# The division of each attention unit stands one step later in the order of a macaron layer on eight cores

### Which function is being tuned?

```python
def na_latent(q, k, v, ck, cv, rel_bias):            # 8 heads of 64
    nb_logits = einsum(q, k_neighbours) * scale + bias
    ctx_logits = einsum(q, ck) * scale
    p = softmax_f32(concatenate([nb_logits, ctx_logits], axis=-1))
    return einsum(p_nb, v_blk) + einsum(p_ctx, cv)

def swa_latent(q, k, v, ck, cv, sink):               # 8 heads, 2 key heads
    band_logits = where(mask, einsum(q, k_band) * scale, NEG_INF)
    ctx_logits = einsum(q, ck) * scale
    p = softmax_f32(concatenate([band_logits, ctx_logits, sink], axis=-1))
    return einsum(p_band, v_band) + einsum(p_ctx, cv)
```

### What does the change do?

Before, the division of a unit is put into the plan in the iteration after that of its last PV. Now it goes to a second list with the number of that iteration and is put into the plan one iteration later. In the neighbourhood attention, where exponentials go in pairs at odd steps, that puts it behind the next pair of exponentials instead of before it; in the sliding window attention behind two steps' exponentials instead of one. What is still in the second list when the row of steps ends is put out there. The loads of weights that GpSimd starts at a division, and no operation itself, move with it.

```diff
-    steps, units, biased, bands, steps_end, ended = [], [], [], [0], {}, []
+    steps, units, biased, bands, steps_end, ended, copied = [], [], [], [0], {}, [], []
...
         if s.no in FILL:
             fillers(FILL[s.no])
+        if copied and copied[0][1] <= s.no - 1:
+            plan.append(("div", copied.pop(0)[0]))
         if ended:
-            plan.append(("div", ended.pop(0)))
+            copied.append((ended.pop(0), s.no))
         while (s.br == 1 or s.no % 2) and done <= i - LOOK[queue[done].br]:
             values_step(queue[done])
             done += 1
         if 0 < i and queue[i - 1].kind == "band":
             plan.append(("mask", queue[i - 1]))
+    plan += [("div", u) for u, _ in copied]
     while done < len(queue):
         if ended:
             plan.append(("div", ended.pop(0)))
```

### What does the profiler show before the change?

One profiled execution on the slowest core, in us unless ns is written; L12 is line 12 of the kernel. 1 busy time (PEld: TensorE's weight loads), 2 busy tenths in 40 slices (PEclk: granted clock), 3 DMA queues, 4 the chain that ended last, 5 costly groups with the idle time before them and its releaser, 6 DMA issues.

```text
span 1840.5 us, 30274 instructions; the slowest of 8 cores (1835.1 to 1840.5 us)
## 1 busy us (share of the span) xinstructions
PE 1767.4 (96%) x9978; PEld 812.4 (44%) x9978; DVE 1133.5 (62%) x1619; ACT 643.5 (35%) x950; POOL 249.3 (14%) x252
## 2 busy tenths in 40 slices
PE   1999999999999999999999999999999999999997
PEld 0434444444444444555434444444444444444444
DVE  1456666666664755677873444468766666666577
ACT  2562111111114756777993222255411111111155
POOL 2000000000003200226661000041100000000050
PEclk9999999999999999999999999999999999999999
DMA  9934423442412655252216101351031110111114
GB/s 191 219 72 66 68 45 53 81 81 46 70 24 103 134 120 101 42 116 68 70 47 126 35 18 35 80 127 46 1 69 35 31 28 15 33 35 35 35 49 181
DMA packets 24245, 130.24 MB, mean 71 GB/s; under 512 B 2720, under 2 KB 6560, under 8 KB 14624
## 3 DMA queue, kind: packets, MB, share of 16 engines
q0 software_dynamic: 14112, 83.02, 25.9%
q1 hardware_dynamic: 9984, 45.29, 7.0%
HBM read 178.67 MB, written 23.59 MB: 110 GB/s over the span
## 4 chain that ended last, share of the span: by engine, by line
PE 87%; DVE 3%; ACT 3%; DMA 3%; issue 3%; POOL 0%; DVEq 0%; ACTq 0%; SPq 0%; POOLq 0%
PE ps L749 38%; PE ps L690 21%; PE ps L767 20%; PE ps L920 4%; PE ps L873 2%; DMA ada_two<-w_ada 2%; DVE tmpn L1162 1%; ACT hT L1015 1%; DVE xT L1157 1%; PE ps L735 1%; DMA wslot<-f1w 1%; ACT sqb L1054 0%; ACT sqb L994 0%; DVE xT L1187 0%; PE ps L817 0%
## 5 line engine op out<-in xcount | busy, mean ns | idle before, releaser
L749 PE MATMUL ps<-hT,wslot 128*128 128x512 bf16 x3520 | 824.0, 379 | 5.4 <-ACT hT L1015 5.3
L1187 DVE SCALAR_TENSOR_TENSOR xT<-ps,scal,xT 128x512 f32<-128x512 f32 (+1 forms) x776 | 545.8, 740 | 204.7 <-PE ps L767 198.0
L749 PEld LDWEIGHTS ps<-hT,wslot 128*128 128x128 bf16 x3520 | 344.5, 98 | 423.2 <-issue 11.2
L767 PE MATMUL ps<-actb,wslot 128*128 128x512 bf16 (+1 forms) x1792 | 443.7, 376 | 6.5 <-DVE actb L1174 2.9
L1025 ACT ACTIVATE sgb<-ps 128x512 f32<-128x512 f32 x220 | 131.2, 596 | 793.9 <-PE ps L749 793.6
L1174 DVE TENSOR_TENSOR actb<-ps,sgb 128x512 bf16<-128x512 f32 x220 | 152.1, 691 | 199.5 <-PE ps L749 179.3
L767 PEld LDWEIGHTS ps<-actb,wslot 128*128 128x128 bf16 x1792 | 173.4, 98 | 214.3 <-issue 14.7
L690 PE MATMUL ps<-hT,w_g 128*128 128x512 bf16 x640 | 144.7, 379 | 0.0
L1275 DVE TENSOR_TENSOR tmpn<-ps,tmpn 128x512 f32<-128x512 f32 x80 | 55.1, 691 | 120.6 <-PE ps L690 116.9
L1015 ACT ACTIVATE hT<-tmpn,scal 128x512 bf16<-128x512 f32 x120 | 82.0, 716 | 74.7 <-DVE tmpn L1162 56.2
L994 ACT ACTIVATE sqb<-xT 128x512 bf16<-128x512 f32 (+1 forms) x164 | 90.1, 600 | 35.8 <-DVE xT L1187 11.9
(11 more groups left out here) (131 smaller groups left out, 1239.3 us busy)
## 6 DMA issues: line engine op xcount, KB each, us to landing
ada_two<-w_ada POOLq DMA_DIRECT2D x16, 1024.0 KB, 17.3
wslot<-f1w POOLq DMA_DIRECT2D x11, 1024.0 KB, 9.9
wslot<-f2w POOLq DMA_DIRECT2D x11, 1024.0 KB, 9.4
scrX<-xT SPq DMA_DIRECT2D x5, 2048.0 KB, 8.2
xT<-scrX SPq DMA_DIRECT2D x5, 2048.0 KB, 13.7
xT<-x_fm POOLq DMA_DIRECT2D x8, 1024.0 KB, 43.8
y_fm<-xT SPq DMA_DIRECT2D x8, 1024.0 KB, 3.9
csT<-c_cs SPq DMA_DIRECT2D x15, 512.0 KB, 3.8
```

Of the source, the lines that this page charges most:

```text
L749: mm = e.matmul(banks[u.b], wv[:, c, j * 128:(j + 1) * 128], hT[:, c, tsl(t)], start=(c == 0), stop=(c == 7))
L767: mm = e.matmul(banks[dn[ph, g, t, dc].b][:, 0:w], wdv[:, j, dc * 128:(dc + 1) * 128], act_in[:, j, cols], start=(g1 == groups[0] and j == 0),
L1187: e.scalar_tensor_tensor(xv, banks[u.b][:, 0:width(ph, g, t)], scal[:, ph, 2, dc, kind(t):kind(t) + 1], xv, ALU.mult, ALU.add).then_inc(ps ...
```

### How fast was the old version?

| what | value |
|---|---|
| time before, median of 3 | 1843.2 us (1842.72 to 1843.47) |
| the profiled execution: its time, the span of its slowest core | 1841.99 us, 1840.5 us |
| spans of the eight cores | 1835.1 to 1840.5 us, granted TensorE clock 0.990 to 0.998 |
| PE (TensorE) busy | 1767.4 us, 96% of the span |
| DVE (VectorE) busy | 1133.5 us, 62% |
| ACT (ScalarE) busy | 643.5 us, 35% |
| POOL (GpSimd) busy | 249.3 us, 14% |
| chain that ended last | PE 87%, DVE 3%, ACT 3%, DMA 3%, issue 3% |

### Did it help?

The kernel now needs 1.6% more time.

The changed kernel took 1871.6 us in the median (1842.96 us for the kernel before beside it); the ratio of the two is 1.0156, 95% interval 1.0143 to 1.0169. It is slower by about 28.7 us, 1.6%.

A forecast was written before the change was run, and what follows sets the result against it. The prediction took TensorE to bound the kernel where the change acts. It counted 0.3 us of TensorE's waits for exponentials and 0.3 us elsewhere as gained: 1843.2 - 0.6 = 1842.6 us, between 1840.3 and 1844.6.

The forecast's parts named there:

- TensorE bounds the kernel where the change acts: Both attentions: TensorE bounds, busy 39.82 of 40 us in the neighbourhood and 29.61 of 30 us in the sliding window.
- ScalarE's 16.7 us of waiting for the copy go away and the exponentials come sooner: At the divisions: most of ScalarE's 16.7 us idle in 27 places goes; following exponentials come up to 2 us sooner.
- A division that moves behind one more exponential shortens nothing: Near the row's end: moving a division (0.75 and 0.63 us) behind one more exponential gains nothing for exponentials before it.
- The gain of 0.6 us in the sum: Whole kernel: 0.3 us gained of TensorE's 2.5 us of waits for exponentials, and 0.3 us elsewhere.
- The waits of TensorE for the copy stay: Attentions: TensorE's 2.7 us of waits for the copy stay; the copy hangs on VectorE's own shuffles and masks.
- The way to slower that was given: Sliding window attention: GpSimd's product behind rope operations delays copy and TensorE, 0.2 us in each of 20 units, 4 us.
- the chance of 0.08: Whole kernel: the chance given to the change being slower by over 0.2%.

### Why was the prediction wrong?

**The cause of the 28.7 us.** With its divisions one step later the kernel took 1871.6 us instead of 1843.0. Before, ScalarE did a unit's logarithm and exponential (1.26 us in the neighbourhood, 1.35 us in the sliding window attention) about when TensorE ran the projection that stands between two units and made no scores: time in which ScalarE has little else to do. One step later, ScalarE idles through the projection (its waits for scores grew from 19.9 to 61.8 us) and divides between exponentials. The score banks have three turns, shared by steps and projections, and a step's turn is freed by the exponential that reads it (for neighbour scores by VectorE's addition of the bias); so TensorE waited 21.3 us for exponentials before projections and scores, where it had waited 0.6 us. With each division moved on by a whole unit, into the next projection, the kernel was as fast as before (1842.0 beside 1841.2 us, ratio 1.0023, interval 0.9980 to 1.0066), though the division is far later; with the logarithm left out of the late division the loss was 6.6 us. Place, not lateness, and ScalarE's time, not a dependence, are what costs.

**"TensorE bounds the kernel where the change acts".** Right for the order before (39.8 of 40 us busy in the neighbourhood attention). It was read as room: an engine that rarely waits can't be slowed by a reordering elsewhere. But ScalarE was busy for 27.9 of 30 us in the sliding window attention. That number stood in the windows that the prediction used, and it left ScalarE 2.1 us of idle time in 30 us, its divisions included. TensorE was busy because ScalarE kept up, and ScalarE kept up because it used the projections' time. Once it idled 1.5 us in the mean for scores in 40 places, it could not. Nor is a larger share of idle time a safeguard: in the neighbourhood attention ScalarE idled for 8.5 of 40 us, and with its divisions alone moved the kernel still lost 11.0 us.

**"ScalarE's 16.7 us of waiting for the copy go away and the exponentials come sooner".** The first half was right: 1.5 us were left. The second half is the step that failed: exponentials that TensorE waits for came later, not sooner, and the sum put nothing for this, where 28.7 us was the measured loss. In the kernel before, behind 19 of the 40 divisions, the next exponential wasn't held up by the division: it waited for scores even so (0.32 us in the unit at 765 us, where TensorE had just left a projection). Behind the other 21, most of them in the sliding window attention, the trace shows no such wait, and how much of the wait for the copy was lost time there isn't measured. So about half of what went away was free, and what came in its place wasn't: with the change, only 4 of the 40 divisions were followed by an exponential that waited for scores. The Trainium skill, "Perfetto Trace Analysis", under Optimization Strategy, has one look for the gaps of the most-contended engine and for what they wait for; the gap that this change closes was ScalarE's, not TensorE's. The trace agrees as far as it goes: closing that gap of 16.7 us gained nothing.

**"A division that moves behind one more exponential shortens nothing".** Right, but only half the sum. It was asked what exponentials gain by going ahead, never which ones the division then goes ahead of. Counted both ways, the 40 divisions of 1.26 to 1.35 us, 52 us in all, leave projections of up to 3.6 us and go where ScalarE has no time to spare; 28.7 us, 55% of that, came out at the end. The gain of 0.6 us in the sum had no row behind it. Of the 2.5 us that TensorE waited for exponentials before PVs, 1.2 went away, beside 22.4 us more of such waits at other places.

**"The waits of TensorE for the copy stay".** They grew from 2.7 to 6.5 us. The copy itself is no longer than before (1.21 us). A side effect of the same delay is likely, though no run parts it: VectorE's masks, which stand in its row with the copies, waited 24.1 us for exponentials instead of 8.1, and with the sliding window divisions alone moved the wait for the copy was 6.6 us.

**The way to slower that was given** was GpSimd's product behind the rope operations, with copies that wait for it, 4 us in all, 1847.2 us. It missed the mechanism: no wait of VectorE or TensorE for that product is in the trace of the changed kernel, and with the product later by a whole unit nothing was lost. The neighbourhood attention, which has few rope operations, lost 11.0 us by itself, the sliding window attention 18.2. The strongest way to slower was another, and the chance of 0.08 far too small.

### What carries over to other kernels?

Before an operation of an in-order engine is moved, look at what the busiest engine does at the old and at the new place: work of a second engine is free in the stretches in which the first gives it nothing, and dear elsewhere, even where the second engine's mean share is 35%. An idle time that a reordering removes is a gain only if the next operation's input was already there. And a stage in which one engine is 99% busy and its supplier 93% has two bounds: count the supplier's slack (here 2.1 us in 30) against what the move puts there and what it leaves empty. A larger slack (8.5 us in 40) saves nothing if it lies in stretches in which the supplier has no input.

### What did the runs show of the hardware?

ScalarE kept the order of its instructions: it idled 2.19 us for the scores of one exponential, and for 2.08 us of that the copy for the division that stood behind it was done. The Trainium skill, "PSUM — Partial Sum Buffer", under Engine vs sequencer instructions, states it: "ScalarE/VectorE/GpSimdE queues are strict FIFO." The trace agrees.

A consistent gap before a shared turn of banks looked like a lack of banks, and "Perfetto Trace Analysis" of the Trainium skill, under Optimization Strategy, says that a consistent bubble on the engine that should be saturated can mean too little PSUM for the next tile. In this case the trace shows another cause: the same three turns sufficed again once the division was put elsewhere (1842.0 us).

TensorE's granted clock fell in the kernels whose gaps grew most. With the projections moved away from the copies, and the divisions as before, it was 0.77 to 0.89 in the windows between 720 and 960 us, so that part of this time ran at 1.2 instead of 2.4 GHz; in the kernel before it was 1.00. TensorE waited for the copy in 30 places, up to 3.2 us each. One of these windows, with TensorE busy for 30.97 of 40 us:

```profile
760.00:800.00 40.00, 30.97 (x282) 13.54 (x276) 19.69 (x22) 18.73 (x23) 4.94 (x5) 0.79 0.25 47
```

The clock did not follow the idle time of a window alone: from 1000 to 1040 us of the same trace TensorE was busy for 29.64 of 40 us at 0.97.

In the changed kernel itself this shows once, 0.91 in the last 20 us of the attentions, and is a likely part of TensorE's 5.2 us of added busy time; it wasn't measured apart.
